# Two weight passes, early modulation panels and the norm chains of a two-block fp32 transformer on one core

## The chip, the cores and the metric

The kernel runs on one core of one Trainium2 chip. The metric is the device time of one execution in microseconds (us), the median of three runs. A profiled execution, taken by the hardware profiler, gives the trace from which all rows below come.

## The reference

Everything is fp32, for one sequence of 256 tokens and a width of 1024. Two kinds of layer follow each other, two layers of each.

The first kind carries 256 context tokens beside the 256 tokens (512 in its first layer, 256 outputs in its second). Each layer makes six modulation vectors (shift, scale and gate, twice) from a condition:

```python
mod_x = (jax.nn.silu(c) @ w_ada[l] + b_ada[l])[:, None, :]
h_x = layer_norm(x) * (1 + sc1) + sh1
p_x = h_x @ w_in                       # keys, values, queries, Fourier input, gates
mix_x = mixer(p_x, kv_all, lw, rope)   # Fourier branch, two attentions, gated sum, @ w_o
x = layer_norm(alpha * x + g1 * mix_x, ln1_g, ln1_b)
x = layer_norm(alpha * x + g2 * relu(h @ w1)**2 @ w2, ln2_g, ln2_b)   # h: x modulated by sc2, sh2
```

The second kind is a feed-forward block, a mixer (compressed and windowed attention beside gated linear attention, merged and multiplied by `w_out`) and another feed-forward block; all three add to x after an RMS norm. The feed-forward block is

```python
(jax.nn.silu(x @ w_gate) * (x @ w_up)) @ w_down      # 1024 -> 2816 -> 1024, four times in all
```

## The kernel before, in words

**Products in three passes.** Activations lie transposed in SBUF, 128 features by tokens, in eight k tiles (`KD`). A product of fp32 accuracy is made of three products of the rounded type fp32r: rounded weights times rounded activations, rounded weights times the activations' remainder, the weights' remainder times rounded activations. `abreast` (L931), `products` (L899), and the two loops of `two_results` (rounded weights L931, remainder L942) issue them; `abreast` is told by the profile as L915.

**The ring of weight panels.** Weights arrive as panels of 128 x 2048 fp32 (1 MB) in a ring of four slots. SP issues each load (L583) once TensorE has begun the panel three places before (`panel_begun`). ScalarE rounds a panel into `ring_hi` (`split`, L1872), POOL subtracts and leaves the remainder in `ring_lo` (L1819, four instructions a panel). A panel taken with `panel(late=True)` starts on its rounded half and waits for the remainder only ahead of its last third. Modulation panels (`w_ada`, kind "a") are used as plain fp32, without rounding. The string `RING` lists the kinds in order, and every engine walks through the same list.

**Banks.** PSUM has eight banks of 512 fp32 columns. Every engine takes them in the same order in a `Tally`; TensorE waits for `bank_read` before it reuses one, the readers wait for `bank_done`.

**Opening.** `first_norm` squares and normalizes tokens as they lie in the input, TensorE turns them (eight tiles of four flips, L959), ScalarE moves them, scales them by the modulation and rounds them (`modulate_tokens`, L1932 and L1936), VectorE makes the remainder (`low_half`, L2675). Scales come from modulation groups of two panels: TensorE multiplies (L899, `ring,silu_c`), ScalarE moves the row out (L1888), TensorE turns it, VectorE sums it up (L2582 to L2588). Groups 0 and 2 serve the first four tiles, 1 and 3 the other four. All eight panels go through the ring: six, then w_in's first panel, then two. The first projection (`project`) starts tile by tile (`early`), a second panel (the small keys) follows after the block bias.

**Modulation groups in the attention.** The other modulation groups are done between units of the attention, at the units listed in `GROUPS`, the last turn at `LAST`.

**Norm chains.** After the mixer and after the MLP the norm's statistics are summed on TensorE. `coefficients` then passes small tiles between TensorE, VectorE and ScalarE: column sums, coefficients, a turn of the rows, a turn of the ends. TensorE fills its first wait with four dummy products (`awake`, L1025). `applied` (VectorE) makes each normalized tile in two instructions, adding the row part (L2812) and scaling (L2818): first instruction of tile i, then second of tile i-1, then the remainder of tile i-2. `two_panels` (TensorE) waits tile by tile for `h_ready`.

**Feed-forward blocks.** `ffn` takes an up and a gate panel by turns, 22 in all; the first of them in `normed_panel`, tile by tile behind the residual, the others in `wide`, each 16 weight tiles by three products of 256 columns. VectorE multiplies each result by the norm's factor (L3224), ScalarE takes the silu (L2346), VectorE multiplies (L3226), ScalarE rounds (L2348), VectorE makes the remainder (L3228). Then eleven down panels go into all eight banks at once.

**Merge.** `merge` (TensorE) multiplies the second mixer's branches by their weights, panel by panel, each only when its remainder is there.

## Time and profile before

| | |
|---|---|
| median of three runs | 2835.11 us (2833.86 to 2836.37) |
| the profiled execution's own time | 2834.24 us |
| its span | 2832.3 us |
| busy: TensorE products, weight loads | 2744.6 us (97%), 2433.1 us (86%) |
| busy: VectorE, ScalarE, POOL | 947.6 us (33%), 1247.8 us (44%), 1756.2 us (62%) |
| HBM read | 415.27 MB, 148 GB/s with the writes |

The span is the time between the first and the last instruction; what lies around it belongs to the execution but to no instruction. "PE" is TensorE's products, "PEld" its weight loads, which overlap the products; DVE is VectorE, ACT ScalarE, SPq the queue on which SP issues transfers. "L931" is line 931 of the kernel. A busy time is the union of the instructions' spans, so the mean length of one product times the count is more than the busy time. The granted clock is a share of TensorE's full speed: 1.00 is 2.4 GHz, 0.50 is 1.2 GHz.

### The profile page before, as it was taken

To read this page: it belongs to the slowest core of one execution; us is meant where nothing else is said; L and a number is where in the kernel's file an instruction comes from. 1 tells how busy PE (TensorE), PEld (TensorE's weight loads), DVE (VectorE), ACT (ScalarE), POOL (GpSimd) and SP (SyncE) were. 2 spreads that over 40 slices of the span, in tenths; PEclk is the share of its full clock that TensorE was granted. 3 is DMA by queue.
4 is the path that set the end of the run, shared out by engine and by line. 5 is a ranking of instruction groups with operands and counts; after the bars stand their busy time and mean duration, and the time that the engine had idled before them with its cause. 6 is when DMAs were issued, how large, how long until landed. Compare 5 with 4: busy or idle time off the path is not lost.

```text
span 2832.3 us, 48340 instructions
## 1 busy us (share of the span) xinstructions
PE 2744.6 (97%) x19897; PEld 2433.1 (86%) x19897; DVE 947.6 (33%) x1905; ACT 1247.8 (44%) x1667; POOL 1756.2 (62%) x1336
## 2 busy tenths in 40 slices
PE   7999999999999899999999999999999999999999
PEld 5766678768888677898989999999999999989999
DVE  3144431341211534443233223454312314354330
ACT  4335532342322446544444444555434435554443
POOL 1402054434454242687978978558998987757996
PEclk8999999999999999999999999999999999999999
DMA  7554623222323244554545567435555557534553
GB/s 222 138 166 148 209 86 93 90 71 93 102 92 97 54 146 151 165 164 150 195 148 176 181 159 215 124 116 169 188 181 166 187 178 187 166 105 156 179 182 122
DMA packets 401894, 418.93 MB, mean 148 GB/s; under 512 B 78891, under 2 KB 371875, under 8 KB 401424
## 3 DMA queue, kind: packets, MB, share of 16 engines
q1 hardware_dynamic: 401712, 416.37, 47.5%
q8 instruction: 131, 2.15, 0.3%
q14 instruction: 51, 0.41, 0.0%
HBM read 415.27 MB, written 3.16 MB: 148 GB/s over the span
## 4 chain that ended last, share of the span: by engine, by line
PE 87%; DVE 5%; ACT 3%; DMA 2%; POOL 1%; issue 1%; SPq 1%; DVEq 0%; ACTq 0%; POOLq 0%
PE ps L931 31%; PE ps L915 23%; PE ps L899 16%; PE ps L942 15%; PE ps L959 2%; POOL ring_r L1819 1%; DMA ring<-in_w_in 1%; ACT ring_hi L1872 1%; DMA ring<-in_w_ada 1%; ACT arena L2120 1%; DVE arena L2951 1%; DVE stat L2937 1%; DVE hT_r L3186 0%; SPq L583 0%; DMA ring<-in_w_branch_gla 0%
## 5 line engine op out<-in xcount | busy, mean ns | idle before, releaser
L1819 POOL TENSOR_TENSOR ring_r<-ring,ring_hi 128x512 fp32r<-128x512 f32 x1328 | 1754.0, 1355 | 1047.2 <-ACT ring_hi L1872 1019.1
L931 PE MATMUL ps<-hT_r,ring_hi 128*128 128x256 f32 (+1 forms) x5952 | 863.1, 303 | 7.4 <-POOL ring_r L1819 3.3
L931 PEld LDWEIGHTS ps<-hT_r,ring_hi 128*128 128x128 f32 x5952 | 796.0, 190 | 62.3 <-issue 14.9
L1872 ACT ACTIVATE ring_hi<-ring 128x2048 fp32r<-128x2048 f32 x312 | 596.4, 1912 | 428.3 <-DMA ring<-in_ffn_w_down 151.4
L915 PE MATMUL ps<-arena_r,ring_hi 128*128 128x256 f32 (+1 forms) x2784 | 438.8, 303 | 7.1 <-DVE arena L3224 3.1
L942 PE MATMUL ps<-hT_r,ring_r 128*128 128x256 f32 (+1 forms) x2976 | 441.2, 301 | 0.0
L942 PEld LDWEIGHTS ps<-hT_r,ring_r 128*128 128x128 f32 x2976 | 402.1, 190 | 19.6
L915 PEld LDWEIGHTS ps<-arena_r,ring_hi 128*128 128x128 f32 x2784 | 385.7, 190 | 30.4 <-DVE arena L3224 3.9
L915 PE MATMUL ps<-arena_r,ring_r 128*128 128x256 f32 (+1 forms) x1392 | 242.3, 302 | 0.0
L915 PEld LDWEIGHTS ps<-arena_r,ring_r 128*128 128x128 f32 x1392 | 201.6, 190 | 10.3
L899 PE MATMUL ps<-arena 128*64 128x128 f32 (+9 forms) x1616 | 184.4, 339 | 9.4 <-ACT arena L2106 3.3
L899 PEld LDWEIGHTS ps<-arena 128*64 128x64 f32 (+4 forms) x1616 | 113.4, 158 | 56.7 <-issue 42.1
L3224 DVE TENSOR_TENSOR arena<-ps,arena 128x256 f32<-128x256 f32 (+1 forms) x176 | 66.5, 419 | 206.9 <-PE ps L942 205.5
L3126 DVE TENSOR_TENSOR arena_r<-arena,arena_r 128x512 fp32r<-128x512 f32 (+1 forms) x64 | 46.4, 730 | 193.6 <-ACT arena_r L2245 193.5
L915 PE MATMUL ps<-hT_r,ring_hi 128*128 128x256 f32 (+1 forms) x400 | 90.9, 352 | 17.2 <-DVE hT_r L2675 13.1
L931 PE MATMUL ps<-arena_r,ring_hi 128*128 128x256 f32 (+1 forms) x592 | 105.2, 329 | 1.7 <-DVE arena L2918 1.7
L3194 DVE SCALAR_TENSOR_TENSOR xT<-ps,xT 128x256 f32<-128x256 f32 x48 | 19.9, 418 | 243.2 <-PE ps L899 222.9
L2120 ACT ACTIVATE arena<-ps,stat,rstd 128x512 f32<-128x512 f32 (+1 forms) x96 | 67.1, 704 | 76.7 <-DVE stat L2941 76.6
L931 PEld LDWEIGHTS ps<-arena_r,ring_hi 128*128 128x128 f32 x592 | 89.2, 190 | 13.0 <-issue 3.2
L2245 ACT ACTIVATE arena_r<-arena 128x512 fp32r<-128x512 f32 (+1 forms) x64 | 33.2, 525 | 150.8 <-PE ps L915 149.0
L3113 DVE TENSOR_TENSOR arena<-arena,ps 128x512 f32<-128x512 f32 (+3 forms) x64 | 32.6, 551 | 195.4 <-ACT arena L2223 195.4
L915 PEld LDWEIGHTS ps<-hT_r,ring_hi 128*128 128x128 f32 x400 | 65.9, 204 | 35.5 <-issue 16.8
(344 smaller groups left out, 2687.8 us busy)
## 6 DMA issues: line engine op xcount, KB each, us to landing
ring<-in_w_in SPq DMA_DIRECT2D x74, 1024.0 KB
ring<-in_w SPq DMA_DIRECT2D x64, 1024.0 KB
ring<-in_w_ada SPq DMA_DIRECT2D x48, 1024.0 KB
ring<-in_ffn_w_up SPq DMA_DIRECT2D x44, 1024.0 KB
ring<-in_ffn_w_gate SPq DMA_DIRECT2D x44, 1024.0 KB
ring<-in_ffn_w_down SPq DMA_DIRECT2D x44, 1024.0 KB
ring<-in_w_in SPq DMA_DIRECT2D x48, 256.0 KB
ring<-in_w_o SPq DMA_DIRECT2D x8, 1024.0 KB
```

The lines of the kernel that those rows point to most:

```text
L899: mm = pe.matmul(o, lhsT, rhs, start=start and j == 0, stop=stop and j == len(passes) - 1, skip_group_check=True)
L915: last[t] = pe.matmul(o, lhsT, rhs, start=start and j == 0, stop=stop and j == n - 1, skip_group_check=True)
L931: mm = pe.matmul(o, w[0], a[x], start=j == 0 and x == 0, stop=False, skip_group_check=True)
L942: mm = pe.matmul(o, w[1], a[0], start=False, stop=j == len(tiles[0]) - 1, skip_group_check=True)
L959: return pe.transpose(o, src, ident)
L1819: ins = pool.tensor_tensor(k.ring_lo[s][:, part], k.ring[s][:, part], k.ring_hi[s][:, part], ALU.subtract)
L1872: act.activation(k.ring_hi[s][:, :], k.ring[s][:, :], ACT.Copy).then_inc(k.hi_ready[s], 1)
L2120: act.activation(prob[:, buf, a, 0:n], ps[:, b, 0:n], ACT.Exp, bias=k.stat[:, 8 * buf + a:8 * buf + a + 1], scale=rstd_cq[:, tt:tt + 1] if ...
L2245: act.activation(hid_hi[:, kt % HID_SLOTS, :], hid[:, kt, :], ACT.Copy).then_inc(S["hid_rounded"], 1)
L3113: dve.tensor_tensor(o, relu(l, j), ps[:, b, 0:n], ALU.mult).then_inc(k.bank_read[b], 1)
L3126: dve.tensor_tensor(hid_lo[:, kt, :], hid[:, kt, :], hid_hi[:, kt % HID_SLOTS, :], ALU.subtract) \
L3224: ins = dve.tensor_tensor(o[:, m, :], ps[:, b, 0:SEQ], rstd2, ALU.mult).then_inc(k.bank_read[b], 1)
```

## The change

It has six parts.

1. *Feed-forward up and gate panels.* The rounded weights meet both halves of h (`h2_both`) in one product of 512 columns that fills a bank: rounded part in columns 0 to 255, remainder part in 256 to 511. All 16 such products of a panel come first, then the 16 products of the weights' remainder. ScalarE copies the second half of the bank to `LOW2`, VectorE adds it into the first half, then scales as before.
2. *Down phase.* The first two k tiles are multiplied into four banks, then two, then two, as these come free.
3. *Merge.* Panels without a wait of their own on the activations are taken late: rounded weights first.
4. *Opening.* Four of the eight first modulation panels leave the ring for buffers of their own (two in `ring_hi` slots that are not yet used, two in the token area once the tokens are normalized). The ring holds w_in's first panel right behind the first four. Turning is cut in two halves around the second group; VectorE moves the second half of the tiles and scales it beside ScalarE, which rounds while it scales.
5. *Norm chain of the mixer.* One modulation group per layer leaves the attention; its two panels are loaded to the arena (`chain_panels`) and multiplied in place of the four dummy products. Its turn follows in the MLP.
6. *Norm chains.* `applied` scales each tile right after its row part. `two_panels` puts 10 (512 tokens) or 7 (256) dummy products ahead of its first wait.

The diff, cut to its core:

```diff
-PANELS_1, PANELS_2 = 176, 108
+PANELS_1, PANELS_2 = 168, 108
-RING = "a" * (ADA_FIRST - 2) + "d" + "aa" + "d" * 9 + "a" * 16 + "dddd" + "a" * 12 + "d" * 50 \
-    + "d" * 10 + "a" * 8 + "dddd" + "a" * 4 + "d" * 50
+RING = "a" * (ADA_FIRST - EARLY_ADA) + "d" * 10 + "a" * 16 + "dddd" + "a" * 10 + "d" * 50 \
+    + "d" * 10 + "a" * 8 + "dddd" + "a" * 2 + "d" * 50
-GROUPS, LAST = ((1, 3, 4, 6, 8, 10, 11, 12, 19, 20, 22, 24, 26, 28), (1, 3, 4, 6, 11, 13)), (30, 14)
+GROUPS, LAST = ((1, 3, 4, 6, 8, 10, 11, 12, 19, 20, 22, 24, 26), (1, 3, 4, 6, 11)), (28, 13)
...
# SP, opening
-            for j in first[SLOTS:ADA_FIRST - 2]:
-                ada(0, j * 256)
             project_first()
+            early_group(2, "third_in")
+            sp.wait_ge(S["token_normed"], 4)
+            sp.wait_ge(k.bank_done[KD % BANKS], KD // BANKS + 1)
+            early_group(3, "fourth_in")
+            sp.dma_start(area(TABLE, HEADS)[0:BUCKETS, :], W["rel_table_2"]).then_inc(S["table_in"], 16)
...
-            for j in first[ADA_FIRST - 2:]:
-                ada(0, j * 256)
             project_second()
-            sp.dma_start(area(TABLE, HEADS)[0:BUCKETS, :], W["rel_table_2"]).then_inc(S["table_in"], 16)
...
# SP, behind the four w_o panels
+                sp.wait_ge(k.panel_begun, first_out)
+                for j, v in enumerate(chain_panels()):
+                    c0 = ((34 if l == 0 else 46) + j) * 256
+                    sp.dma_start(v, rows(W["w_ada"][1:2])[:, :, c0 - MODS * P:c0 - MODS * P + 256]).then_inc(S["group_in"], 16)
                 feature_rows("ln1", l)
...
# TensorE, first_norm
                 modulate()
+                pe.wait_ge(S["token_normed"], T.next("token_normed", 4))
+                turned(range(KD // 2))
                 modulate()
                 pe.wait_ge(S["first_vec_in"], T.next("first_vec_in", 16 * len(FIRST_VEC)))
                 vectors(0, 1)
-                pe.wait_ge(S["token_normed"], T.next("token_normed", 4))
-                for kt in range(KD):
...
                 modulated_last()
-                modulate()
+                turned(range(KD // 2, KD))
# TensorE, project
-                    early(range(KD // 2), ((0, 0), (0, 1)), True)
-                    modulate()
+                    early(range(2), ((0, 0), (0, 1)), True)
+                    modulate("third_in")
+                    early(range(2, KD // 2), ((0, 0), (0, 1)))
                     pe.wait_ge(k.lo_ready[s], T.split_rounds(s))
-                    early(range(2), ((1, 0),))
+                    early(range(1), ((1, 0),))
+                    modulate("fourth_in")
+                    early(range(1, 2), ((1, 0),))
                     modulated_last()
# TensorE, coefficients and two_panels
-                awake(b, 4 if tiles else 2)
+                turned = T.last()
+                if group:
+                    modulate("group_in")
+                else:
+                    awake(b, 4 if tiles else 2)
...
                 part(3)
+                awake(bs[0], 10 if n == TOK else 7)
                 w = view(panel(), 0, KD, 256)
# TensorE, feed-forward
+            def high_weights(bs, w, kt):
+                for b, m in zip(bs, range(2)):
+                    mm = pe.matmul(ps[:, b, :].rearrange("p (x t) -> p x t", x=2), w[0][:, kt, m * P:m * P + P], k.h2_both[:, kt],
+                                   start=kt == 0, stop=False, skip_group_check=True)
...
+            def low_weights(bs, w, kt):
+                return [pe.matmul(ps[:, b, 0:SEQ], w[1][:, kt, m * P:m * P + P], h2[0][:, kt, :], start=False,
+                                  stop=kt == KD - 1, skip_group_check=True) for b, m in zip(bs, range(2))]
+            def wide_halves(panels):
+                for _ in range(panels):
+                    w = view(panel(late=True), 0, KD, 256)
+                    bs = [bank() for _ in range(2)]
+                    for kt in range(KD):
+                        high_weights(bs, w, kt)
+                    s, low_of[0] = low_of[0], None
+                    pe.wait_ge(k.lo_ready[s], T.split_rounds(s))
+                    for kt in range(KD):
+                        mms = low_weights(bs, w, kt)
...
                     if kt == 0:
-                        bs = [bank() for _ in range(KD)]
-                    if kt < FT - 2:
+                        bs = []
+                        for tiles in (range(4), range(4, 6), range(6, KD)):
+                            bs += [bank() for _ in tiles]
+                            for j in range(2):
+                                abreast([ps[:, bs[m], 0:SEQ] for m in tiles],
...
# TensorE, merge
+                        if j in (1, 2) or sem == "ob_split" and j == 3:
+                            w = view(panel(late=True), 0, KD, 256)
+                            two_results(SEQ, [tile(w, m, x_split, ALL) for m in range(2)])
+                            continue
# ScalarE, opening, second half of the tiles
+                    for part, scale, shift in affine(kt):
+                        ins = act.activation(k.h[0][:, kt, part], normed[:, kt, part], ACT.Identity, scale=scale, bias=shift)
+                    ins.then_inc(S["h_rounded"], 1)
# ScalarE, feed-forward pair
+                    def low_moved(m, b, v):
+                        act.wait_ge(k.bank_done[b], v)
+                        act.activation(low[:, m, :], ps[:, b, SEQ:2 * SEQ], ACT.Copy).then_inc(S["low_moved"], 1)
...
+                    for m in range(2):
+                        low_moved(m, *up[m])
                     split()
-                    skip(2)
-                    if first:
-                        split()
+                    for m in range(2, 4):
+                        low_moved(m, *T.take())
+                    split()
# VectorE, feed-forward pair
                         for m, (b, v) in enumerate(tiles):
-                            dve.wait_ge(k.bank_done[b], v)
+                            dve.wait_ge(S["low_moved"], T.next("low_moved"))
+                            ins = dve.tensor_tensor(ps[:, b, 0:SEQ], ps[:, b, 0:SEQ], low[:, 2 * g + m, :], ALU.add)
+                        ins.then_inc(S["tiles_summed"], 1)
+                        dve.wait_ge(S["tiles_summed"], T.next("tiles_summed"))
+                        for m, (b, v) in enumerate(tiles):
                             ins = dve.tensor_tensor(o[:, m, :], ps[:, b, 0:SEQ], rstd2, ALU.mult).then_inc(k.bank_read[b], 1)
# VectorE, applied
+                for kt in range(KD):
+                    b, v = parts[kt] if kt < 3 else T.again(parts[kt % 3][0])
...
+                    if kt >= 2:
+                        low(kt - 2)
+                    dve.wait_ge(k.bank_done[scale[0]], scale[1])
+                    dve.wait_ge(*k.moved((b, v)))
+                    ins = dve.tensor_tensor(out[:, kt, cols], x, ps[:, scale[0], 0:n], ALU.mult)
```

## Rows read from the trace of the kernel before

**Rows 1.** The page, parts 1 and 4: busy time, and the chain by engine.

```profile
PE 2744.6 (97%) x19897; PEld 2433.1 (86%) x19897; DVE 947.6 (33%) x1905; ACT 1247.8 (44%) x1667; POOL 1756.2 (62%) x1336
...
PE 87%; DVE 5%; ACT 3%; DMA 2%; POOL 1%; issue 1%; SPq 1%; DVEq 0%; ACTq 0%; POOLq 0%
```

**Rows 2.** Windows: length, then PE, PEld, DVE, ACT, POOL busy, clock, DMA, GB/s.

```profile
1500.00:1523.00 23.00, 23.00 (x194) 23.00 (x194) 7.88 (x12) 11.26 (x9) 23.00 (x18) 1.00 0.59 184
...
700.00:750.00 50.00, 50.00 (x223) 41.39 (x222) 5.41 (x9) 12.69 (x13) 25.14 (x20) 1.00 0.32 104
```

**Rows 3.** Timeline of PE, first feed-forward block: start, length, instructions.

```profile
1507.15 4.00 PE L931 MATMUL ps<-hT_r,ring_hi 128*128 128x256 f32 x32
...
1512.91 4.00 PE L931 MATMUL ps<-hT_r,ring_hi 128*128 128x256 f32 x32
```

**Rows 4.** Timeline of PE, MLP of the first layer: two panels' starts.

```profile
632.98 7.42 PE L931 MATMUL ps<-hT_r,ring_hi 128*128 128x512 f32 x32
...
643.86 6.51 PE L931 MATMUL ps<-hT_r,ring_hi 128*128 128x512 f32 x28
```

**Rows 5.** Timeline of POOL, up phase and down phase, the pause before in brackets.

```profile
1504.30 46.17 POOL L1819 TENSOR_TENSOR ring_r<-ring,ring_hi 128x512 fp32r<-128x512 f32 x34
...
1631.01 5.05 POOL L1819 TENSOR_TENSOR ring_r<-ring,ring_hi 128x512 fp32r<-128x512 f32 x4 [0.77 <-ACT ring_hi L1872]
```

**Rows 6.** Two lines' instructions (min/median/max ns), and a group's mean ns.

```profile
L3224 DVE TENSOR_TENSOR arena<-ps,arena x176: 407/416/427, 1499.0 to 2756.8; 128x256 f32<-128x256 f32 x96, 128x256 f32 x80
...
L3226 DVE TENSOR_TENSOR arena<-arena x44: 742/1368/1767, 1505.7 to 2758.3; 128x512 f32 x40, 128x512 f32<-128x512 f32 x4
...
L2508 ACT ACTIVATE arena<-ps 128x256 f32<-128x256 f32 x16 | 5.9, 383 | 8.7 <-PE ps L899 8.7
```

**Rows 7.** Waits of PE: us in total, times, longest us.

```profile
PE ps L915 <- DVE hT_r L2675: 13.1, 5, 3.2
...
PE ps L915 <- DVE arena L3224: 3.1, 4, 0.8
...
PE ps L915 <- POOL ring_r L1819: 2.5, 5, 1.0
```

**Rows 8.** Timeline of PE, opening.

```profile
24.29 4.28 PE L959 MATMUL ps<-const,hT 128*128 128x128 f32 x32
...
34.88 6.03 PE L899 MATMUL ps<-hT_r,ring_hi 128*128 128x512 f32 x16 [2.52 <-ACT ring_hi L1872]
...
48.45 1.26 PE L915 MATMUL ps<-hT_r,ring_hi 128*128 128x512 f32 x4 [2.57 <-DVE hT_r L2675]
...
52.58 2.08 PE L915 MATMUL ps<-hT_r,ring_hi 128*128 128x512 f32 x4 [2.02 <-DVE hT_r L2675]
...
63.01 9.16 PE L931 MATMUL ps<-hT_r,ring_hi 128*128 128x512 f32 x32
```

**Rows 9.** Timeline of ACT, opening.

```profile
45.85 1.09 ACT L1932 ACTIVATE arena<-arena,mods 128x256 f32<-128x256 f32 x2 [2.41 <-DVE vecT L2668]
```

**Rows 10.** Timeline of SP's queue, opening.

```profile
22.37 0.39 SPq L583 DMA_DIRECT2D ring<-in_w_in  x1
...
31.18 1.03 SPq L583 DMA_DIRECT2D ring<-in_w_ada  x2
```

**Rows 11.** Windows of the opening.

```profile
28.00:30.00 2.00, 2.00 (x30) 1.45 (x31) 0.36 (x2) 1.89 (x5) 0.00 (x0) 1.00 1.10 348
30.00:32.00 2.00, 2.00 (x23) 1.32 (x14) 0.51 (x1) 1.97 (x5) 0.00 (x0) 1.00 0.32 79
```

**Rows 12.** Timeline of PE, end of the first layer's attention.

```profile
344.48 1.93 PE L899 MATMUL ps<-ring,silu_c 128*32 128x256 f32 x32
```

**Rows 13.** Timeline of PE, chain of the first layer's mixer norm.

```profile
572.58 1.97 PE L1025 MATMUL ps<-const 128*128 128x256 f32 x8
...
583.25 1.19 PE L915 MATMUL ps<-hT_r,ring_hi 128*128 128x512 f32 x2 [3.19 <-DVE hT_r L2675]
```

**Rows 14.** Window behind that wait.

```profile
584.00:586.00 2.00, 2.00 (x7) 1.52 (x6) 0.96 (x2) 1.60 (x4) 0.00 (x0) 0.50 0.31 77
```

227 lines of the change are left out of this document (142 added, 85 removed).

## Prediction, before the change was run

> **What bounds the kernel now.** I read first the page: TensorE is busy 97% of the span, and the chain that ended last runs through it for 87% [rows 1]. So only two things can pay: less work on TensorE, or the waits in which it stands idle (2832.3 - 2744.6 = 88 us). Next I read the window table for what TensorE itself is limited by. In an up phase of the last four feed-forward blocks its weight loads (PEld) are busy the whole of the window, 23.00 of 23 us; in the first block's MLP, whose products are 512 columns wide, they are busy 41.39 of 50 us [rows 2]. So the narrow products are paced by their weight loads, the wide ones by their columns. The timeline gives both prices: a panel of 48 products of 256 columns starts 5.76 us after the one before [rows 3], 0.120 us each; a panel of 48 products of 512 columns takes 10.88 us [rows 4], 0.2267 us each. Two narrow products cost 0.240 us, one wide one 0.227 us.
>
> **The change, part by part.**
>
> *Up and gate panels of the four feed-forward blocks.* Before, each of 16 pairs (k tile, half panel) takes three narrow products. Now the rounded weights meet both parts of h in one product of 512 columns, and the weights' remainder keeps one narrow product: 16 x 0.2267 + 16 x 0.120 = 5.55 us instead of 5.76, 0.213 us less. A block has 22 such panels; the first waits tile by tile for h and gets nothing, so 21 x 4 x 0.213 = 17.9 us. Not shown by any row: a wide product whose moving operand lies in two runs of 256. Bounds: 0.2267 us as the wide one in [rows 4], or 0.240 as two narrow ones, which gives nothing; I take the former, since it has the same width, type and loads.
> What pays for it: ScalarE copies the second half of each bank out (four copies of 128x256 per pair of panels, 0.38 us each as L2508 [rows 6]) and VectorE adds it back (four more instructions at the 0.42 us of L3224 [rows 6]). Both are far from full (ScalarE 11.26, VectorE 7.88 of 23 us [rows 2]), so 1.5 and 1.7 us more per 11.1 us fit. The engine without room is POOL: in this phase it ran 34 instructions in 46.17 us without a pause [rows 5], 5.43 us for a panel's four, and a panel now gives it 5.55. So it must not get slower. The row by line answers: VectorE's product of a PSUM and an SBUF tile (L3224) lasts 407 to 427 ns with POOL busy beside it, while the one of two SBUF tiles (L3226) stretches from 742 to 1767 [rows 6]. The added sum reads one PSUM and one SBUF tile, as L3224 does, so I cost it at nothing to POOL. (The Trainium skill, SBUF — State Buffer, Who interferes with whom, says the same: only VectorE instructions with two SBUF inputs or in a two-port mode share a port with GpSimd's reads. A sum by the opposite assumption is the third rival below, worked out from rows.) The copy waits for the panel's end, and behind it on ScalarE stand the rounding of the panel three ahead and the silu. That rounding now starts about 0.9 us after the panel's end; its load is issued one panel earlier and the panel is used 11 us later, so the delay is covered by the ring's lead. If that lead is gone, see the third rival.
> A rule that speaks against this part: the Trainium skill, TensorE: Matmul & The Clock Gate, Back-to-back issue gap, gives the isolated gap as N/2.4 + 2.5 ns. By it two narrow products take 218 ns and one wide 216, and the whole part would give about 84 x 16 x 2.5 ns = 3.4 us instead of 17.9. The trace disagrees for this stream, 0.120 us against the 109 ns that rule gives for 256 columns, so the measured rates decide, and the rule's outcome is the first rival.
>
> *Start of the down phase.* All eight banks are asked for at once, and TensorE waits 3.1 us in four waits for VectorE's last products [rows 7]. Now four, two and two are asked for, with 24 and 12 products (2.9 and 1.4 us) between. The last pair is later than before by a copy and a sum (0.8 us) and still ready by then: 3.1 us gained (bounds 0 and 3.1).
>
> *Panels of the merge that start on the rounded half alone.* They take the waits of L915 for POOL, 2.5 us in five [rows 7]. The order of products changes, not their number. I take 2.5 (bounds 0 and 2.5).
>
> *Opening.* TensorE turns eight normalized tiles in one go (4.28 us) before the first half of h can be scaled, then waits 2.52 us for the rounded w_in panel, and 2.57 and 2.02 us for the second half of h; the second projection starts at 63.01 us [rows 8]. Each tile of h costs ScalarE a scaling of 1.09 us and a rounding after it, and the second half starts at 45.85 [rows 9]. SP issues w_in at 22.37, behind two 1 MB modulation panels, and the last two of these only at 31.18 [rows 10], because they wait for slots of the ring. After: w_in follows the fourth panel, at about 17.5, and the four remaining modulation panels go to buffers of their own without a slot. Turning four tiles, then the second group, gives scales at about 25.5 instead of 29.6 and rounded weights at about 27 (landing behind 4 MB, then 1.9 us). The first two tiles are done by 31.3, the third group's panels are there, and the fourth's land at about 37 (some 11 MB from 4 us on, at the opening's 348 GB/s [rows 11]). The fourth group is turned at about 40.6, and the second half of h takes ScalarE 4 x 1.09 with VectorE scaling beside it: last tile at 46.3, projection done by 48.6 where before it was 58.6. The block bias follows, so the second projection starts at 53.5 against 63.01: 9.5 us. A stretch at half clock or a late landing costs some, so 8.5 (bounds 0, if the fourth group is as late as before, and 12, all of those waits and the half-clock stretches). On SP the wait for the normalized tokens now stands ahead of the tables, the small vectors and the small keys; these are wanted at 49 us at the earliest, and SP is free for them soon after 25, when the queue has room, where it came to its last modulation panels at 31.
>
> *A modulation group in the chain of the mixer's norm.* It takes 1.93 us of TensorE in the attention [rows 12] and moves into the 1.97 us of dummy products in the chain [rows 13], whose end is set by VectorE; ScalarE's copy of 0.6 us falls between two square roots. Its two panels go to arena space free since the branches and are queued 40 us earlier; behind them on SP stand the feature rows and the first w1 panel, not due before 555 us. Twice 1.93 would be 3.9; part of the attention's end waits for the softmax anyway, so 3.0 (bounds 0 and 3.9).
>
> *First tile scaled at once, and fills.* The first tile of the norm is ready one VectorE instruction earlier, which the fill hides where there is one. The 10, 10 and 7 fill calls show as two rows each, of 1.97 / 8 = 0.246 us: 13.3 us into the three waits of the chains, which are 13.1 - 2.57 - 2.02 = 8.5 us in all [rows 7, 8], 3.19 the first [rows 13]. So the fill outlasts the waits by 4.8 us. In return there is the stretch at 1.2 GHz behind the first wait, a granted clock of 0.50 with TensorE full [rows 14]: from 583.25 to about 589, so 2.9 us lost, at most 8.7 over all three. Net +3.9 if the fills run and end at full clock, and 18.1 - 8.7 = 9.4 slower if all of them run at half; the clock is already down when the first begins and came back before after some six busy us, so between the two: about 0, which I take.
>
> Sum: 17.9 + 3.1 + 2.5 + 8.5 + 3.0 + 0 = 35.0 us. The profiled execution took 2834.24 us (2832.3 of span), 0.9 below the median of 2835.11, so 2835.1 - 35 = 2800.
>
> **Rivals.**
> 1. The wide product brings nothing (two runs of 256 cost like two products, or another engine keeps 5.76 us): 2800 + 17.9 = 2818. For it: no row shows this operand. Against: the rates of [rows 3, 4]. By the Trainium skill's gap rule (TensorE: Matmul & The Clock Gate, Back-to-back issue gap) 3.4 us of the gain would be left, 2814.5.
> 2. The opening is set by the bytes in flight, not by slots: the fourth group lands no earlier, 2800 + 8.5 = 2808.5. For it: the queue is full until 30 us; against: it runs dry after 30, at 79 GB/s, because SP waits [rows 11].
> 3. Slower: the copies on ScalarE make each rounding late, and POOL runs dry. Then a panel costs POOL its contended 5.43 us plus the pause that it has in the down phase, 0.77 us [rows 5]: 6.2 us against 5.76, 84 x 0.44 = 37 us more instead of 17.9 less: 2800 + 17.9 + 37 = 2855. It decides once a rounding ends after POOL is done with the panel before. Against: POOL had no pause in 46 us, and the ring holds three panels of lead.
> 4. The diff does not do what it says for the chains: the fills cost up to 9.4, the group brings nothing: 2800 + 9.4 + 3.0 = 2812.
>
> **How the numbers follow.** Forecast 0.70, first rival 0.12, second 0.09, third 0.05, fourth 0.04. The range reaches from all terms at their upper bounds (17.9 + 3.1 + 2.5 + 12 + 3.9 + 3.9 = 43 us, 2792, and 4 us for the first panels and other waits that I gave nothing) to the first rival with a little of the fills' cost (2820). No change that can be told is 0.2%, 5.7 us; the three runs before span 2.5 us. Faster by more 0.92, slower by more 0.06, between 0.02.
>
> **What would show it.** Right: up panels start 5.55 us apart, POOL still without pauses, no wait of L915 for L3224; the second projection starts near 53 us; the mixer's chains as long as before. Wrong: panels 5.76 us or more apart, POOL pausing for ScalarE in the up phase, or TensorE at half clock right through the fills.

## The result, and the profile after

The changed kernel takes 2817.32 us (median of 4, 2814.78 to 2820.75) where the kernel before took 2834.71 beside it: ratio 0.9939, interval 0.9922 to 0.9956. Timed twice more it gave 2816.3 (0.9927, 0.9913 to 0.9940) and 2816.74 (0.9935, 0.9921 to 0.9948). So it is faster by 17 to 19 us, where 35 were forecast. The profiled execution took 2820.75 us, the slowest of the four; its span is 2818.9. The page, parts 1 and 4, as in [rows 1]:

```profile
PE 2738.3 (97%) x18527; PEld 2372.7 (84%) x18527; DVE 1018.1 (36%) x2093; ACT 1292.0 (46%) x1835; POOL 1756.1 (62%) x1336
...
PE 85%; DVE 4%; POOL 3%; DMA 2%; ACT 2%; issue 1%; SPq 0%; DVEq 0%; POOLq 0%; ACTq 0%
```

TensorE is busy 6.3 us less, in 1370 products fewer, and the span fell by 13.4 us in this execution, so 7.1 us of waits went too. The share of TensorE in the chain fell from 87% to 85% and POOL's rose from 1% to 3%.

**The feed-forward blocks do what was costed.** Timeline of TensorE and of POOL, first block, and the window of [rows 2] (its columns as there):

```profile
1501.40 3.82 PE L1530 MATMUL ps<-hT_r,ring_hi 128*128 128x512 f32 x16
1505.05 2.08 PE L1538 MATMUL ps<-hT_r,ring_r 128*128 128x256 f32 x16
1506.97 3.82 PE L1530 MATMUL ps<-hT_r,ring_hi 128*128 128x512 f32 x16
...
1497.02 140.34 POOL L1901 TENSOR_TENSOR ring_r<-ring,ring_hi 128x512 fp32r<-128x512 f32 x104 [24.29 <-ACT ring_hi L1954]
...
1500.00:1523.00 23.00, 23.00 (x137) 20.41 (x136) 11.77 (x22) 13.44 (x17) 23.00 (x18) 1.00 0.63 195
```

A panel starts 5.57 us after the one before (5.76 in [rows 3]; 5.55 forecast): 3.65 us for 16 wide products, 0.228 each, and 1.92 for 16 narrow ones, 0.120 each. The weight loads are no longer busy throughout (20.41 of 23 us). The moving operand in two runs of 256 costs no more than one run of 512 (0.228 against the 0.2267 us of [rows 4]). POOL works 140 us without a pause, 5.40 us for a panel's four instructions, and is not slowed. The added sums and copies, by line (min/median/max ns):

```profile
L3350 DVE TENSOR_TENSOR ps<-ps,arena x176: 415/423/433, 1499.2 to 2744.8; 128x256 f32<-128x256 f32 x176
...
L2431 ACT ACTIVATE arena<-ps x176: 366/382/393, 1497.2 to 2744.3; 128x256 f32<-128x256 f32 x176
```

They last what was forecast (0.42 and 0.38), and the sum does not stretch beside a busy POOL. From the second panel's start to the down phase the first block takes 117.07 us (1495.66 to 1612.73) where it took 122.12, and the other three the same: 5.05, 4.96, 5.04 and 4.96 us less. The panels make 16.2 of these 20.0 (84 x 0.193), the down phase's banks 3.8; the four waits of L915 for L3224 in [rows 7] are gone.

**The opening waits nearly as long as before.** Timeline of TensorE, as in [rows 8]:

```profile
31.48 1.23 PE L923 MATMUL ps<-hT_r,ring_hi 128*128 128x512 f32 x4 [4.33 <-DVE hT_r L2798]
...
40.01 1.93 PE L923 MATMUL ps<-arena,silu_c 128*32 128x256 f32 x32
...
46.00 1.20 PE L939 MATMUL ps<-hT_r,ring_hi 128*128 128x512 f32 x4 [1.64 <-DVE hT_r L2775]
...
54.64 5.05 PE L1507 MATMUL ps<-arena 33*128 33x8 f32 x30 [1.70 <-DVE arena_r L2971]
59.62 2.93 PE L955 MATMUL ps<-hT_r,ring_hi 128*128 128x512 f32 x6
```

The second projection starts at 59.62 instead of 63.01; 53.5 was forecast. From 17 us on TensorE waits 8.8 us (the rows above and three short ones) where it waited 9.8. The wait ahead of the block bias (1.70) is new, and the bias behind it takes 5.05 us instead of 3.51, its second half at half clock.

The fourth modulation group cannot be multiplied before its panels have landed. SP's issues of that group by line (min/median/max ns, first and last start), the time from issue to landing of the four early panels, and the same product in a run that comes to it earlier (`e9_group_opening`, below); last, ScalarE's rounding of w_in's first panel, changed kernel:

```profile
L635 SPq DMA_DIRECT2D arena<-in_w_ada x2: 2923/3658/4392, 21.9 to 26.4; - x2
DMA to landing us min/median/max: 11.3/13.3/13.5
...
39.60 1.94 PE L917 MATMUL ps<-arena,silu_c 128*32 128x256 f32 x32 [0.54 <-DMA arena<-in_w_ada]
...
26.30 1.91 ACT L1954 ACTIVATE ring_hi<-ring 128x2048 fp32r<-128x2048 f32 x1 [2.91 <-DMA ring<-in_w_in]
```

The group's second panel is issued at 26.4 and lands 13.5 us later, at 39.9; TensorE multiplies it at 40.01. The four early panels land at 29.3, 32.3, 35.3 and 39.9 us. A TensorE that is there earlier waits for the transfer, as the third line shows.

**The fill outlasts its wait.** Chain of the first layer's mixer norm, timeline of TensorE, then of VectorE:

```profile
578.51 6.28 PE L1057 MATMUL ps<-const 128*128 128x256 f32 x20
584.44 1.28 PE L939 MATMUL ps<-hT_r,ring_hi 128*128 128x512 f32 x4
...
580.16 0.69 DVE L2798 TENSOR_TENSOR hT_r<-arena,hT_r 128x512 fp32r<-128x512 f32 x1
...
588.00 0.75 DVE L2935 SCALAR_TENSOR_TENSOR xT<-xT,vecT,ps 128x512 f32<-128x512 f32 x1 [4.70 <-PE ps L923]
```

The first tile of h is ready at 580.85; TensorE comes to it at 584.44, 3.6 us late. It is late for VectorE too, which waits 4.70 us for the row part of the fifth tile (4.25 before), since TensorE makes the last four of those parts between its products. The window from 579 to 581 shows the clock at 0.50 inside the fill:

```profile
579.00:581.00 2.00, 2.00 (x6) 1.55 (x6) 2.00 (x4) 1.94 (x5) 0.00 (x0) 0.50 0.00 0
```

**The group's place in the attention fills with waits.** Waits of TensorE from 340 to 362 us before, and from 337 to 359 after (the same stretch, 3.4 us earlier):

```profile
PE ps L899 <- ACT arena L2106: 2.7, 3, 1.9
```
```profile
PE ps L923 <- ACT arena L2197: 4.5, 5, 1.9
```

The product group of 1.93 us ([rows 12]) is gone, and the waits for the softmax on ScalarE are 1.8 us longer.

### The profile page after: what moved, and what is told of

Its sections match the earlier page's. It is cut to its first block, busy times and chain, and to the rows that moved or that the text cites. A ratio compares the mean times of both kernels' runs of the same rounds, so it can differ in the third digit from the quotient of the medians.

```text
span 2818.9 us, 46155 instructions
## 1 busy us (share of the span) xinstructions
PE 2738.3 (97%) x18527; PEld 2372.7 (84%) x18527; DVE 1018.1 (36%) x2093; ACT 1292.0 (46%) x1835; POOL 1756.1 (62%) x1336
## 4 chain that ended last, share of the span: by engine, by line
PE 85%; DVE 4%; POOL 3%; DMA 2%; ACT 2%; issue 1%; SPq 0%; DVEq 0%; POOLq 0%; ACTq 0%
PE ps L955 20%; PE ps L939 20%; PE ps L923 16%; PE ps L1530 12%; PE ps L966 10%; PE ps L1538 6%; POOL ring_r L1901 3%; PE ps L983 2%; ACT ring_hi L1954 1%; DMA ring<-in_w_in 1%; PE ps L1057 1%; ACT arena L2211 1%; DVE arena L3074 1%; DVE stat L3060 1%; DVE hT_r L3311 1%
## 5 line engine op out<-in xcount | busy, mean ns | idle before, releaser
L955 PE MATMUL ps<-hT_r,ring_hi 128*128 128x256 f32 (+1 forms) x3264 | 526.2, 319 | 6.9 <-POOL ring_r L1901 2.7
L955 PEld LDWEIGHTS ps<-hT_r,ring_hi 128*128 128x128 f32 x3264 | 467.4, 192 | 61.2 <-issue 14.9
L1530 PE MATMUL ps<-hT_r,ring_hi 128*128 128x512 f32 x1408 | 345.1, 394 | 3.4 <-DVE hT_r L3311 3.4
L1530 PEld LDWEIGHTS ps<-hT_r,ring_hi 128*128 128x128 f32 x1408 | 258.6, 190 | 55.8 <-DVE hT_r L3311 3.9
L966 PE MATMUL ps<-hT_r,ring_r 128*128 128x256 f32 (+1 forms) x1632 | 266.3, 316 | 0.0
L966 PEld LDWEIGHTS ps<-hT_r,ring_r 128*128 128x128 f32 x1632 | 235.1, 191 | 19.6
L939 PE MATMUL ps<-arena_r,ring_r 128*128 128x256 f32 (+1 forms) x1232 | 213.2, 306 | 0.0
L1538 PEld LDWEIGHTS ps<-hT_r,ring_r 128*128 128x128 f32 x1408 | 185.8, 192 | 9.9
L1538 PE MATMUL ps<-hT_r,ring_r 128*128 128x256 f32 x1408 | 188.2, 283 | 0.0
L939 PEld LDWEIGHTS ps<-arena_r,ring_r 128*128 128x128 f32 x1232 | 178.4, 191 | 10.3
L3350 DVE TENSOR_TENSOR ps<-ps,arena 128x256 f32<-128x256 f32 x176 | 66.9, 426 | 150.1 <-ACT arena L2431 149.9
L2431 ACT ACTIVATE arena<-ps 128x256 f32<-128x256 f32 x176 | 58.0, 382 | 135.5 <-PE ps L1538 135.3
```

The costliest lines, as they stand in the source:

```text
L939: last[t] = pe.matmul(o, lhsT, rhs, start=start and j == 0, stop=stop and j == n - 1, skip_group_check=True)
L955: mm = pe.matmul(o, w[0], a[x], start=j == 0 and x == 0, stop=False, skip_group_check=True)
L966: mm = pe.matmul(o, w[1], a[0], start=False, stop=j == len(tiles[0]) - 1, skip_group_check=True)
L1530: mm = pe.matmul(ps[:, b, :].rearrange("p (x t) -> p x t", x=2), w[0][:, kt, m * P:m * P + P], k.h2_both[:, kt], start=kt == 0, stop=False ...
L1538: return [pe.matmul(ps[:, b, 0:SEQ], w[1][:, kt, m * P:m * P + P], h2[0][:, kt, :], start=False, stop=kt == KD - 1, skip_group_check=True) ...
L2431: act.activation(low[:, m, :], ps[:, b, SEQ:2 * SEQ], ACT.Copy).then_inc(S["low_moved"], 1)
```

## A measure that takes the clock out

The runs of one kernel differ by up to 12 us. In the changed kernel what differs is the granted clock. Each run lists its mean over the span: the changed kernel's 14 runs lie between 2813.2 us at 0.991 and 2820.8 at 0.988. Work at half clock takes about twice as long (eight dummy products 1.97 us at full clock in [rows 13], 3.78 at half in the kernel with short fills below), so time x mean clock is what the run would take at full clock, if TensorE were busy in every stretch at half clock, and time x (1 - clock) what the clock cost it. In the changed kernel the product spreads less than the time (standard deviation 1.4 us against 2.5 over the 14 runs); in the kernel before it spreads as much (2.1 both), without the fills more (3.8 against 2.4). All runs of each kernel, means in us (five further variants are left out):

| kernel | runs | time | at full clock | lost to the clock |
|---|---|---|---|---|
| before | 49 | 2836.3 | 2802.7 | 33.6 |
| changed | 14 | 2817.0 | 2786.0 | 31.0 |
| changed, narrow up and gate panels | 11 | 2833.1 | 2802.4 | 30.7 |
| before with parts 1 to 3 alone | 5 | 2818.3 | 2780.0 | 38.3 |
| changed, no fills | 5 | 2817.4 | 2779.7 | 37.8 |
| changed, short fills | 4 | 2811.0 | 2778.7 | 32.3 |
| changed, group back in the attention | 5 | 2813.6 | 2786.6 | 27.0 |
| changed, opening mended | 5 | 2817.5 | 2785.3 | 32.1 |
| changed, mixer's wait filled | 5 | 2816.2 | 2787.4 | 28.7 |
| short fills, opening mended | 9 | 2809.3 | 2776.9 | 32.5 |
| short fills, opening mended, group back | 8 | 2808.0 | 2779.6 | 28.4 |

The clock is given to three decimals, so a single product is good to 1.4 us; differences of 1 us between rows of 4 or 5 runs mean nothing.

The condition does not hold equally for all kernels. Windows of a half-clock stretch in the first norm chain (columns as in [rows 2]), without fills, then the changed kernel:

```profile
578.70:588.90 10.20, 7.79 (x19) 5.07 (x18) 6.50 (x10) 7.28 (x13) 0.00 (x0) 0.50 0.25 66
...
575.10:581.90 6.80, 6.80 (x17) 4.41 (x16) 5.10 (x8) 4.26 (x8) 0.00 (x0) 0.50 0.00 0
```

Without fills TensorE waits in part of the slow stretch, and a wait does not get longer by the clock; the table books half of it as lost all the same. Added up over the profiled executions, from the clock's records in the traces:

| kernel | profiles | us at half clock | TensorE idle in them | half of its busy time there |
|---|---|---|---|---|
| before | 1 | 62.5 | 16.6 | 22.9 |
| before with parts 1 to 3 alone | 1 | 78.7 | 19.0 | 29.8 |
| changed, no fills | 1 | 76.9 | 15.5 | 30.7 |
| changed | 3 | 65.8 to 69.5 | 7.6 to 10.4 | 29.1 to 29.5 |
| changed, short fills | 1 | 56.1 | 6.3 | 24.9 |

The last column is the better estimate of what the clock cost. By it the clock cost the changed kernel some 6 us more than the kernel before, where the first table has 2.6 less; and comparisons in the first table between a kernel with fills and one without are off by 3 to 5 us in both columns.

## The experiments

The kernel before ran beside each group of variants (medians 2836.03, 2835.57, 2836.28, 2838.61, 2835.18). Ratios are to those.

### Fills away

```diff
-                awake(bs[0], 10 if n == TOK else 7)
```

> The changed kernel (2817.3 us) without the 10, 10 and 7 dummy products ahead of the first tiles of h; nothing else moves. My step said that they cost about nothing. Theory now: in the changed kernel's trace the fills end 4.2, 2.8 and 2.4 us after the point at which h would have been ready by the chain's length before (9.4 us in all), and the half clock behind the three waits is 6.8, 3.4 and 3.4 us long where it was 10.2, 10.2 and 6.8, which gives back 6.8 us; net the fills cost 2.6, so without them 2814.7. Rival 1: the clock they keep is worth more than they last, then up to 5 us slower, 2822. Rival 2: they cost nothing but their length, then 9 us faster, 2808.

Measured: 2818.03 us, 0.9935 (0.9922 to 0.9949): the time of the changed kernel. The first table gives 6.3 us less work and 6.8 more lost to the clock, but overstates both (the second has 1.4 more lost). The chains themselves tell more. TensorE makes eight row parts in a chain (products of nine rows); from the first to the last the three chains take 53.5 us together without fills, 56.2, 58.1 and 58.3 in three profiles of the changed kernel and 55.4 before (with the same fills, the variants below have 56.4 to 59.3, and 53.5 once, in the run with TensorE's code moved, where less of the chains lies at half clock). So in the changed kernel's chains the fills cost 2.7 to 4.8 us, the theory's net being 2.6, though nothing of it shows in the whole time. In the profile without fills the opening, which lies ahead of every fill, happens to be 2.2 to 3.2 us longer, with more of it at half clock; what else hides the gain stays open. The step that costed the fills at nothing is not confirmed by this.

### Group back in the attention

The lists of panels and of groups as before, the two loads and the products in the chain taken out, four dummy products in their place.

```diff
-                if group:
-                    modulate("group_in")
-                else:
-                    awake(b, 4 if tiles else 2)
+                awake(b, 4 if tiles else 2)
```

> The changed kernel with the modulation group back in the attention of both layers (two panels through the ring, four dummy products in the chain as before). My step took 3.0 us for the move, so 2820.3 by it. Theory now: in the attention TensorE waits for the softmax on ScalarE wherever the group is gone, so its 1.93 us only change into waits (their sum in the last stretch rises by about as much), and the time stays at 2817 within 1.5 us. Rival: the group kept TensorE busy in a stretch that now falls to half clock (3.4 us at 356.7 and 6.8 us at 1152), so with it back these stretches go and the time is 4 to 5 us shorter, 2812.5.

Measured: 2812.14 us, 0.9919 (0.9905 to 0.9932), the rival's number. At full clock it stands 0.6 us above the changed kernel, which is no difference; what it gains it gains from the clock (27.0 lost instead of 31.0). In its profile no stretch at half clock lies near 356, where the changed kernel has one, but one at 1151.8 still. Of the changed kernel's two other profiles one has a stretch near 355, the other none, and neither has one near 1150, so these stretches do not hang on the group alone. The interval overlaps that of the changed kernel (0.9921 to 0.9948 in its last timing), so that the group is better off in the attention is likely and not shown. That its move gives no 3 us is shown.

### Narrow panels again

```diff
-                normed_panel(h2, halves=True)
-                wide_halves(1)
+                normed_panel(h2)
+                wide(1)
```

and so in the loop; ScalarE's copies and VectorE's sums go with it.

> The changed kernel with the up and gate panels of the four feed-forward blocks in three narrow products again (no copy by ScalarE, no sum by VectorE); the down phase in 4, 2 and 2 banks, opening, chains and merge stay. Theory: a panel is 5.76 us again instead of the 5.57 measured, 84 x 0.193 = 16.2 us, all of it on the path: 2833.5. Rival: behind the blocks TensorE meets a panel that is late whatever it does (3.1 and 3.2 us at the mixer's first sparse panels where it was 1.9 and 2.0, and 1.0 more in the third block's first panel, each with a stretch of half clock), so that a part of the 16.2 was given back there; then only 7 to 9 us more, 2825.

Measured: 2832.7 us (11 runs), 0.9991 (0.9982 to 1.0000). Its panels start 5.76 us apart again; at full clock the step is 16.4 us, 84 x 0.193 = 16.2 forecast by the theory. The wide product's gain is on the path, all but 0.2 to 1.8 us of it: the sparse panels and the third block's start make TensorE wait 8.0 us with narrow panels (1.9, 2.0 and twice about 2 us) and 8.2 to 9.8 in three profiles of the changed kernel.

### Parts 1 to 3 alone

The kernel before with the feed-forward blocks and the merge of the changed one.

> The kernel before with the feed-forward blocks and the merge of the changed one (parts 1 to 3); opening, attention, chains and fills stay as they were. By my sum these parts give 17.9 + 3.1 + 2.5 = 23.5 us and the other three 11.5: 2812 from 2835.5, and the changed kernel should have been far below it. Theory now, by the ledger of the changed kernel's traces: the blocks and the merge give some 22 us, of which the sparse panels of the second mixer and the third block's start take some 5 back; the other three parts give about nothing together (3 in the opening, as much lost in attention and chains): 2816 to 2818, equal to the changed kernel. Rival: the other parts cost time (fills 3 to 4 us), then this kernel is 3 us faster than the changed one, 2813.

Measured: 2818.11 us, 0.9936 (0.9923 to 0.9950), the same as the whole change. At full clock these parts give 22.7 us by the first table, and 23.1 with half of TensorE's busy time at half clock taken off both spans (2809.4 and 2786.3); my sum had 23.5. By the second table the clock costs this kernel 29.8 us where it cost 22.9, so that 16 us are left of the 23 between the two profiled executions, and 18 between the medians. Opening, group and chains give nothing together: the opening is shorter than here by 4.6 to 5.6 us, the attention of the first layer longer by 1 to 2 and the three chains by 1 to 3 (table in the section on the prediction).

### TensorE's code moved

64 dummy products of 8 columns in TensorE's first wait, ahead of the turning of the context.

```diff
+                if kt == 0:
+                    for _ in range(64):
+                        pe.matmul(ps[0:32, b, 0:8], ident[0:32, 0:32], ident[0:32, 0:8], ...)
```

> The changed kernel with 64 tiny dummy products (32 x 32 weights, 8 columns) in TensorE's first wait for the tokens, where it has 5.9 us; they move all later code of TensorE by 128 instructions and change no other work. Theory: the loads that come late at the third feed-forward block (5.1 us of transfer instead of 4.2) and at the second mixer's sparse panels (11.4 us for three instead of 10.4) do so because a fetch of TensorE's code (16 KB, about 1 us, once in some 14 us) falls into them; moved by half a fetch, these two places lose their new wait of 1.0 and 1.2 us and most of the half clock behind them: 4 to 8 us faster than 2817, if no other load takes the collision. Rival: the late loads have another cause (TensorE's earlier arrival), then the waits stay as they are and the time too, 2817 within 1.5.

Measured: 2814.28 us (2810.39 to 2821.18), 0.9932 (0.9919 to 0.9946); at full clock 2786.5, unchanged. The padding did not move the fetches where it mattered: at the third block's start the load still took 5.05 us with a fetch inside, and the two waits (2.2 and 1.3 us) stayed; those at the sparse panels were 2.3 and 3.3. The run tells nothing on the theory, and its 3 us lie in the clock.

### The changed kernel again, opening mended, mixer's wait filled, group and opening

These four ran beside each other on one chip.

> The changed kernel once more, unaltered, beside its variants on one chip. By its first four runs 2817.3 (2814.8 to 2820.8). If the waits at the loop's branch and at the sparse panels belong to the program, they return in this profile at the same places (2.4 and 1.0 us; 3.1 and 3.2 us); the stretches at half clock may differ.

Measured: 2816.3 us, 0.9927 (0.9913 to 0.9940). The waits return (2.1 and 0.75 us at the loop's branch, 2.8 and 2.5 at the sparse panels), the stretches at half clock lie elsewhere: none at 2148, where the first profile had 6.8 us.

```diff
-                split()
                 act.wait_ge(*k.moved(modulated_last()))
...
-                modulate_tokens(normed, slice(0, TOK), affine, kts=range(KD // 2))
+                modulate_tokens(normed, slice(0, TOK), affine, kts=range(2))
+                split()
+                modulate_tokens(normed, slice(0, TOK), affine, kts=range(2, KD // 2))
```

and `vectors(1, 3)` ahead of TensorE's last tiles.

> The changed kernel with two edits in the opening: ScalarE scales and rounds the first two tiles ahead of the rounding of w_in's panel (it waited 2.9 us for that panel with the scales at hand), and the late vectors are turned ahead of the last four tiles again, as in the kernel before. Theory: my step missed 3 us of the opening by the first (first product at 31.5; now at about 29.9, and the fourth group at 38 instead of 40.0) and 3 us by the second (the block bias waits 1.70 us for VectorE's read of the bank it now shares, at half clock behind; now 0.8 or less): second projection at 55.5 to 57 instead of 59.6, 3 to 4 us faster, 2813.5. Rival: the fourth group's bytes land no earlier than 39.5, so that the first edit gives nothing: 58, 2815.7.

Measured: 2816.77 us, 0.9934 (0.9920 to 0.9947). In its profile the second projection starts at 57.3, so 2.3 us earlier, the wait ahead of the bias is 0.93 us instead of 1.70; the first product still comes at 31.26, since ScalarE can round h only when TensorE has turned the last token (26.0) and then has 3.3 us of tiles and 1.9 of weights to do in either order. The rival's mechanism came out: the fourth group's panel lands at 39.5, TensorE multiplies it at 39.88, and of the 2.3 us 1.1 come from the late vectors, turned 8 us earlier, the rest from the half clock, which catches less of the bias. On the time nothing is left of it: 0.7 us at full clock.

```diff
-                for _ in range(2):
-                    by_token(view(panel(), 0, KD, 256), 0, 256)
+                by_token(None, 0, 256, 6)
+                by_token(view(panel(), 0, KD, 256), 0, 256)
```

where the last argument is the number of dummy calls ahead of the panel's wait.

> The changed kernel with 6 dummy products (some 3 us) ahead of the wait for the sparse panels of the second mixer, in both layers (3.14 and 3.21 us of waiting, with 3.4 and 6.8 us at half clock behind). Theory: the half clock behind these waits comes from the idle TensorE; filled, the wait costs the same 3.1 us but the clock stays: 1.7 and 3.4 us less, 2812 to 2814. Rival: the half clock there has to do with other things, or the fill outlasts the wait: 2817 or slower.

Measured: 2815.73 us, 0.9929 (0.9915 to 0.9943). The fill sits exactly in the wait, and the clock stays up there; it falls 30 us later, for 6.8 us, at the attention's first products. Timeline of TensorE and windows of this kernel:

```profile
1745.18 2.86 PE L1057 MATMUL ps<-const 128*128 128x256 f32 x12
1747.96 0.39 PE L923 MATMUL ps<-ring_hi,hT_r 128*128 128x256 f32 x1
...
1744.00:1750.00 6.00, 6.00 (x48) 4.71 (x47) 2.28 (x6) 2.64 (x4) 6.00 (x6) 1.00 0.20 25
1780.00:1786.00 6.00, 6.00 (x31) 5.78 (x31) 3.78 (x11) 3.41 (x10) 0.00 (x0) 0.50 0.47 153
```

The changed kernel has two stretches of 3.4 us there (1749.3 and 1783.5): the same sum, in one profile of each. So the rival holds here, a filled wait need not save its half clock.

> The two together that each alone bid for a gain: the modulation group back in the attention (2812.1 alone) and the opening of the other run of this call. If they add: 2808.5. If the gain of the former lay in where its code and its half clock happen to fall, the sum stays at 2812 or above.

Measured: 2815.25 us, 0.9919 (0.9906 to 0.9933). They do not add. In this run's profile TensorE comes to the fourth group 0.54 us before its panel (the row in the section on the result).

### Opening mended, with no fills, no fills and the group back, short fills

In these ScalarE scales one tile, not two, ahead of the weights (`range(1)` and `range(1, KD // 2)` in the diff above).

> The changed kernel without the fills in the chains, the late vectors turned early again, and ScalarE scaling and rounding one tile ahead of w_in's panel. Theory: the ledger puts the fills at 1.6 us in the first layer's mixer chain and 1.8 in the second's, and the opening's edits at 2 to 3.5 us (second projection at 56 to 57): 2811. Rival: half clock that the fills kept away comes back in the same measure, and only the opening's 2.5 remain: 2814.

> The same with the modulation group back in the attention. Theory: its place makes no difference in the first layer (waits for the softmax take its time) and costs 1.9 us in the second: 2812, within 1 of the run before it in this call. Rival: the 2812 against 2817 measured for the group alone was real: 2806.

> The changed kernel with fills of 4, 4 and 3 calls (2.0 and 1.5 us at full clock, where the waits are 3.2, 3.2 and 2.1) and the opening of the others. Theory: a fill shorter than the wait costs nothing, and keeps part of the clock: 2810, at least as fast as without fills. Rival: the clock falls all the same, and it is equal to the run without fills.

Measured: 2814.63 (0.9922, 0.9908 to 0.9935), 2811.97 (0.9919, 0.9905 to 0.9933) and 2806.32 us (0.9901, 0.9884 to 0.9918). The first has its rival's number, the second its theory's, and the third stands apart, as its theory had it. In the three profiles the first product of the opening comes at 29.9 to 30.1 instead of 31.5, and the fourth group still at 40.0 to 41.0.

### Short fills alone, the same again, with the group back, with a fill in the opening

```diff
-                awake(bs[0], 10 if n == TOK else 7)
+                awake(bs[0], 4 if n == TOK else 3)
```

> The changed kernel with fills of 4, 4 and 3 calls instead of 10, 10 and 7, nothing else. Theory: it is the length of the fills that took back what the group and the chains won, so that this edit alone gives most of the way from 2816.5 to 2806.3: 2808 to 2810. Rival: the fills cost little and the opening or the lie of the half clock made the 2806.3: 2814 to 2817.

> Short fills and the mended opening once more, the kernel that gave 2806.3 (2804.8 to 2816.7). If that was chance: 2812 or more. If it holds: 2805 to 2808.

> The same with the modulation group back in the attention of both layers. Theory: the group's place gives 1.9 us in the second layer and nothing in the first, so 2 us slower than the run before it in this call. Rival: the group costs where it is now (2812.1 against 2817 with long fills, 2812.0 against 2814.6 without), then 3 to 5 us faster, 2802 to 2804.

> Short fills and the mended opening, with 8 instead of 3 dummy calls ahead of TensorE's first wait for h in the opening (2.4 us of waiting, which 5 calls of 0.49 us fill). Theory: the stretch at half clock behind that wait (3.4 to 6.8 us, near 32) goes, which is worth 1 to 2 us at the second projection's start if the later stretch near 56 does not grow in its place. Rival: the clock falls later instead, as it did behind the filled wait in the second mixer, and nothing is won.

Measured: 2811.27 (0.9909, 0.9893 to 0.9926), 2811.5 (0.9909, 0.9892 to 0.9925), 2809.02 (0.9898, 0.9882 to 0.9915) and 2810.2 us (0.9900, 0.9883 to 0.9916), with the kernel before at 2838.61. The short fills alone do it, as the theory had it. The three chains take 49.8 us together, from the first to the last row part, where they took 53.5 without fills and 56.2 to 58.3 with the long ones; the other profiles with short fills have 49.4 to 50.8, those without 52.8 and 53.1. The second run fell between its two forecasts (its interval overlaps that of the first timing, 0.9884 to 0.9918); the third is 2.5 us faster than the second, with overlapping intervals, so that neither theory nor rival on the group's place is decided. Chain of the first layer's mixer norm in the kernel with short fills alone, timelines of TensorE and VectorE:

```profile
577.12 3.78 PE L1057 MATMUL ps<-const 128*128 128x256 f32 x8
580.34 1.97 PE L939 MATMUL ps<-hT_r,ring_hi 128*128 128x512 f32 x4
...
578.66 0.69 DVE L2798 TENSOR_TENSOR hT_r<-arena,hT_r 128x512 fp32r<-128x512 f32 x1
```

At half clock even 4 calls last 3.78 us and end 1 us behind the first tile of h (579.35), but TensorE lets VectorE stand for less time (2.79 us in the same place instead of 4.70, and 3.26 without fills, where the first products for h run at half clock). The fourth run's fill in the opening (8 calls in place of 3 there) wins nothing that can be told.

### The two ends side by side

> The changed kernel, beside the best version. Theory (the fills' length costs some 7 us): the ratio to before stays at 0.993, 10 us above the best version. Rival (the chip of the last call favours every variant): 0.991.

> Fills of 4, 4 and 3, mended opening, group in the attention: 0.990 by its first runs, so some 28 us below the kernel before and 8 to 10 below the changed one. Rival: 0.992 or more, no different from the changed kernel.

Measured on one chip: 2816.74 us, 0.9935 (0.9921 to 0.9948), and 2808.7 us, 0.9902 (0.9887 to 0.9917). The version with short fills, mended opening and the group in the attention is 8 us faster than the changed kernel and 26 faster than the kernel before; the intervals do not meet. Most of it is the short fills': alone they gave 0.9909.

## Why the prediction was right or wrong

The direction held, and the time lies in the range; the size was off by half. Parts 1 to 3 gave in their own stages what was forecast. What failed are the opening (the landing of its last panel), the modulation group, the chains with their fills, and the clock, which had no term and took back some 6 us. Stages of the profiled executions in us, from marks in TensorE's timeline:

| stage | before | changed, three profiles | parts 1 to 3 | no fills | short fills |
|---|---|---|---|---|---|
| start to second projection | 63.0 | 59.1 to 60.1 | 64.7 | 62.3 | 60.1 |
| from there to the first chain's first row part | 514.5 | 516.1 to 517.3 | 515.0 | 516.8 | 514.3 |
| three chains, first to last row part | 55.4 | 56.2 to 58.3 | 55.3 | 53.5 | 49.8 |
| second chain's last row part to third's first | 303.4 | 301.9 to 303.9 | 303.1 | 303.4 | 303.4 |
| four blocks, second panel to down phase | 488.3 | 468.3 | 468.3 | 468.3 | 468.3 |
| down phase to the next block's second panel, three times | 773.5 | 776.3 to 780.0 | 775.5 | 776.1 | 774.2 |

1. **Up and gate panels: right.** 17.9 forecast, 16.2 by the panels' starts and 16.4 by the run with narrow panels. The first rival (two runs of 256 cost like two products) fell; so did the outcome by the Trainium skill, TensorE: Matmul & The Clock Gate, Back-to-back issue gap, which would have left 3.4: the narrow products of this stream stay at 0.120 us, above what that rule gives. POOL was not slowed by the added sum (5.40 us for a panel's four instructions against 5.43 in [rows 5]), in agreement with the Trainium skill, SBUF — State Buffer, Who interferes with whom (415 to 433 ns beside a POOL that never paused), and ScalarE's later rounding stayed inside the ring's lead: the third rival fell with it.
2. **Down phase and merge: right in their stages.** 3.1 and 2.5 forecast; 3.8 in the four blocks, and 1.45 and 1.51 us in the two merges (from the first merge product to the next block's second panel 72.34 and 72.41 us before, 70.89 and 70.90 after). With the panels 23.0 by these stretches and 22.7 at full clock, 23.5 in the sum.
3. **Opening: 8.5 forecast, 2.9 to 3.9 in three profiles, of it 0.8 to 1.8 with the clock's share taken off.** The step that failed is "the fourth's land at about 37": the fourth group's second panel landed at 39.9, was multiplied at 40.0 and turned at 42.8, not at 40.6. In every profile with this opening that panel lands between 39.2 and 40.2 us (18 of them), so that with the loads issued as they are no other order of TensorE's and ScalarE's work brings the group earlier. That is the second rival's mechanism, "the fourth group lands no earlier" (before, it was multiplied at 40.84). The queue ran at 347 to 355 GB/s until 37 us and at 77 from 38 to 40, where this panel was still under way, and with it small tables that SP had issued behind it; why its end is slow was not found. The panel of w_in was late by its bytes as well: it landed at 26.3, so that its rounded weights came at 28.2 and not "at about 27", and the first product at 31.5. That alone did not cost the time: with a tile moved ahead of the weights the first product came at 29.6 to 30.1 and the fourth group still at 39.9 to 41.0. The second failing step is "the block bias follows": with more groups turned behind the first projection's banks, the bias takes the bank that holds the projection's first result, and waits 1.70 us until VectorE has read it, of which the prediction had no row, since before the bank was another. Some 0.8 of it is due to the late vectors, which ScalarE needs for that result and which are now turned behind the projection (0.93 where they are turned early). Half clock makes the bias 1.5 longer.
4. **Modulation group: 3.0 forecast, nothing found.** The step was "part of the attention's end waits for the softmax anyway, so 3.0". The rows above show the waits grow by 1.8 of the 1.93 us in the first layer: the bound of 0 was the right end there, since the group was cover for the softmax. In the second layer up to 1.5 us may be won (303.4 to 301.9 between the chains in two of three profiles), but the run with the group back is no slower.
5. **Fills: 0 forecast, 0.7 to 2.9 us longer chains than before, 2.7 to 4.8 longer than without fills.** The term was mis-sized, and that the whole time came out equal to the run without fills is no confirmation of it. What the sum missed is that the choice was not between these fills and none: fills of 4, 4 and 3 calls make the chains 3.7 us shorter than none, and the kernel 6 us faster (2811.0 against 2817.0 and 2817.4). The length of the first fill lay between the prediction's bounds (20 rows in 6.28 us; 4.9 at full clock by [rows 13], 9.8 at half), and the prediction left out that TensorE owes VectorE the row parts of the last four tiles while it multiplies, so that a late TensorE makes VectorE late.
6. **The clock had no term.** The sum took the half-clock stretches where [rows 14] shows one and otherwise as they were. Half of TensorE's busy time in them is 22.9 us before and 29.1 to 29.5 in the changed kernel. Most of the growth lies in the last row of the table: the merges should make it 3.0 shorter, and it is 2.8 to 6.5 longer, with 6.4 to 8.8 us lost to half clock there where before it was 1.7. With parts 1 to 3 alone it is 6.8, with narrow panels 7.6, so it does not hang on the wide products. What makes the clock fall there more often than before was not found; variants that do the same work differ in it by more than most terms of the sum.

## What to carry to other kernels

Cost a freed slot by what waits there next: work taken out of a stretch whose other engine is as late comes back as waiting. Read when each load lands before moving work ahead of it. Size a dummy fill by the wait and by the slower of the two clocks, and look at what the filled engine owes to others meanwhile. Where two variants differ by a few microseconds, read every run's granted clock first, compare the stage that was changed beside the whole time, and use time x clock only between kernels whose TensorE is equally busy in the slow stretches.

## What the runs showed of the hardware

**TensorE stands where its program goes back to the start of its outer loop.** At the third block's first panel the profile names h as what TensorE waited for, in the changed kernel twice. Timelines of TensorE and VectorE, and the queues of the transfers from 2143.9 to 2149 us (packets, MB, share):

```profile
2147.24 0.72 PE L1530 MATMUL ps<-hT_r,ring_hi 128*128 128x512 f32 x2 [2.41 <-DVE hT_r L3311]
...
2149.95 1.22 PE L1530 MATMUL ps<-hT_r,ring_hi 128*128 128x512 f32 x2 [0.99 <-DVE hT_r L3311]
...
2142.46 1.23 DVE L3311 SCALAR_TENSOR_TENSOR hT_r<-xT,vecT,hT_r 128x256 fp32r<-128x256 f32 x1 [1.48 <-ACT hT_r L2406]
...
q8 instruction: 2, 0.03, 2.8%
```

VectorE was done with the first tile at 2143.7, 3.5 us before TensorE began it; and in these 5 us code was fetched twice (queue q8, 16 KB each). The Trainium skill, Runtime: NRT & Kernel Launch, Instruction fetch mechanics, says that a taken branch to code outside the fetched pages stalls until that is fetched; the rows agree with it, and no run here tried the loop without its branch. The wait is there in the profiles of all 20 kernels and repeats: 2.1 to 2.7 us in 18 of them (2.36 before), and each time TensorE goes on 3.0 to 3.2 us after a fetch of about 1.1 us began. In the other two, both without fills, the wait is 3.6 and 3.8 us, and the fetch lasted 2.2. Queue q8 in the 3.2 us around that fetch (packets, MB, share of 16 engines), changed kernel (2144.0 to 2147.2) and no fills (2141.2 to 2144.4):

```profile
q8 instruction: 1, 0.02, 2.1%
...
q8 instruction: 1, 0.02, 4.4%
```

A second wait of 0.75 to 1.9 us shows in some variants and not in others; what decides that was not found.

**A fetch of code in the middle of a load goes with a late load, often.** The load of that block's gate panel took 4.2 us before and 5.1 after, with a 16 KB fetch inside. At the second mixer's sparse panels the wait follows the moment at which ScalarE gets the panel (timelines of ScalarE, then of TensorE, changed kernel):

```profile
1743.66 1.06 ACT L1951 ACTIVATE ring_hi<-ring 128x1024 fp32r<-128x1024 f32 x1 [8.99 <-DMA ring<-in_w_in]
...
1749.83 0.58 PE L923 MATMUL ps<-ring_hi,hT_r 128*128 128x256 f32 x1 [3.14 <-POOL ring_r L1901]
```

Before, the wait was 1.90 us. With a fetch 7.3 to 7.8 us ahead of the products before the wait it is 3.1 to 3.3 us (four of four), 8.0 to 9.0 ahead 2.3 to 3.1, and with the fetch elsewhere mostly 1.9 to 2.4; but twice it is 3.2 and twice 2.8 with the fetch elsewhere. These bounds were drawn after the waits had been seen. So the fetch is not the only cause, and the one run meant to move it did not.
